# The filter network's third layer with its two halves on different partitions

**Profile.** The page is one execution under the profiler, slowest core; times in us unless marked ns, Lnnn a source line. Parts: engine busy times, 40 slices in busy tenths (PEclk is TensorE's granted clock), DMA queues, the critical chain, the costliest instruction groups (busy, mean ns, idle before and its releaser), DMA issues.

```text
span 2180.8 us, 27986 instructions
## 1 busy us (share of the span) xinstructions
PE 2171.8 (100%) x11714; PEld 1865.5 (86%) x11714; DVE 1306.2 (60%) x1613; ACT 1009.5 (46%) x1182; POOL 52.1 (2%) x76
## 2 busy tenths in 40 slices
PE   9999999999999999999999999999999999999999
PEld 8888888888888888888898889878888888888887
DVE  7868557776777775444655665456555555444445
ACT  6444446545545554333655444445433344334443
POOL 1030000000000000000001010000000000000000
PEclk9999999999999999999999999999999999999999
DMA  9655656555555555555566555546666665555552
GB/s 332 204 179 165 221 174 201 186 194 193 193 186 184 191 176 208 185 186 191 163 206 201 156 173 194 193 135 213 190 185 188 191 193 187 185 190 191 193 191 99
DMA packets 268718, 412.41 MB, mean 189 GB/s; under 512 B 6901, under 2 KB 246709, under 8 KB 249904
## 3 DMA queue, kind: packets, MB, share of 16 engines
q1 hardware_dynamic: 265152, 397.30, 55.7%
q0 software_dynamic: 2432, 11.74, 1.5%
q10 hardware_dynamic: 1008, 1.58, 0.2%
HBM read 408.48 MB, written 2.11 MB: 188 GB/s over the span
## 4 chain that ended last, share of the span: by engine, by line
PE 96%; DMA 1%; DVE 1%; ACT 1%; issue 0%; SPq 0%; DVEq 0%; ACTq 0%
PE bank L1422 34%; PE bank L1438 18%; PE bank L1467 11%; PE bank L1462 11%; PE bank L1463 11%; PE bank L1425 2%; PE bank L1426 2%; PE bank L1440 2%; DMA raw<-in_w_in 1%; PE bank L1318 1%; PE bank L1276 0%; ACT whi L420 0%; DVE M L1191 0%; PE bank L1345 0%; PE bank L1400 0%
## 5 line engine op out<-in xcount | busy, mean ns | idle before, releaser
L720 DVE TENSOR_TENSOR wlo<-raw,whi 128x2048 fp32r<-128x2048 f32 (+1 forms) x373 | 854.6, 2293 | 783.6 <-ACT whi L420 783.2
L420 ACT ACTIVATE whi<-raw 128x2048 fp32r<-128x2048 f32 (+1 forms) x373 | 714.0, 1916 | 794.3 <-PE bank L1467 436.4
L1422 PE MATMUL bank<-hh,whi 128*128 128x512 f32 x3392 | 823.6, 395 | 2.2 <-DVE hh L737 1.1
L1422 PEld LDWEIGHTS bank<-hh,whi 128*128 128x128 f32 x3392 | 625.6, 189 | 132.9 <-DVE hh L737 1.6
L1438 PEld LDWEIGHTS bank<-hh,wlo 128*128 128x128 f32 x3392 | 429.5, 188 | 18.0 <-DVE wlo L720 0.9
L1438 PE MATMUL bank<-hh,wlo 128*128 128x256 f32 x3392 | 434.9, 281 | 0.1
L1462 PE MATMUL bank<-whi,hh 128*128 128x512 f32 x1072 | 422.4, 394 | 0.0
L1463 PE MATMUL bank<-whi,hh 128*128 128x512 f32 x1072 | 421.2, 393 | 0.0
L1467 PE MATMUL bank<-wlo,hh 128*128 128x512 f32 x1072 | 270.3, 394 | 0.0
L1462 PEld LDWEIGHTS bank<-whi,hh 128*128 128x128 f32 x1072 | 201.5, 188 | 47.4 <-DVE M L788 0.2
L1467 PEld LDWEIGHTS bank<-wlo,hh 128*128 128x128 f32 x1072 | 201.3, 188 | 46.7
(11 more groups left out here) (233 smaller groups left out, 907.7 us busy)
## 6 DMA issues: line engine op xcount, KB each, us to landing
raw<-in_mlp_w SPq DMA_DIRECT2D x128, 1024.0 KB, 5.4
raw<-in_ffn_w_up SPq DMA_DIRECT2D x88, 1024.0 KB, 5.1
raw<-in_ffn_w_down SPq DMA_DIRECT2D x44, 1024.0 KB, 4.8
raw<-in_w_in SPq DMA_DIRECT2D x33, 1024.0 KB, 5.8
raw<-in_fox_w_in SPq DMA_DIRECT2D x32, 1024.0 KB, 5.4
raw<-in_fox_w_in SPq DMA_DIRECT2D x16, 1032.0 KB, 5.4
raw<-in_w_out SPq DMA_DIRECT2D x16, 1024.0 KB, 4.8
raw<-in_fox_w_out SPq DMA_DIRECT2D x16, 1024.0 KB, 4.7
```

The source lines that it names most:

```text
L420: e.activation(whi[i % RING][:, 0:n], raw[i % RAW][:, 0:n], ACT.Copy).then_inc(s_hi, 1)
L720: e.tensor_tensor(wlo[i % RING][:, 0:n], raw[i % RAW][:, 0:n], whi[i % RING][:, 0:n].bitcast(F), ALU.subtract).then_inc(s_lo, 1)
L1422: e.matmul(bank[b][:, :], wh[:, k, s], hh[:, kk, :], start=kk == 0, stop=False)
```

**Old kernel.**

| what | value |
|---|---|
| time, median of 3 runs | 2182.36 us (2182.2 to 2182.39) |
| the profiled execution | 2182.6 us, span 2180.8 us |
| TensorE matmuls busy | 2171.8 us (100% of the span) |
| VectorE busy | 1306.2 us (60%) |
| ScalarE busy | 1009.5 us (46%) |
| granted TensorE clock, mean | 0.999 |
| window 61.50 to 87.00 us: TensorE, VectorE, ScalarE busy | 25.50, 24.06, 12.48 us |
| share of TensorE in the chain that ended last | 96% |

**Reference program.**

```python
def implicit_filters(feat, t, w1, b1, fr1, w2, b2, fr2, w3):
    h = jnp.sin(f32(fr1) * (feat @ f32(w1) + f32(b1)))      # (256, 33) @ (33, 64)
    h = jnp.sin(f32(fr2) * (h @ f32(w2) + f32(b2)))         # (256, 64) @ (64, 64)
    h = h @ f32(w3)                                         # (256, 64) @ (64, 1536)
    ...
    decay = jnp.exp(-t * jnp.abs(deltas)[None, :])
    return h[:, :D_HYENA] * decay, h[:, D_HYENA:] * decay   # forward lags, backward lags
```

**Modification.** The third layer's weights are laid out as two stacks of 64 partitions: the forward lags' weights on partitions 0 to 63, those of the backward lags on 64 to 127. For that the hidden values must lie on both halves: the second layer's weight matrix is given twice side by side, so its matmul writes 128 partitions, and the sine behind it works on 128 partitions. The third layer's matmuls then take their 64 rows from one half or the other by turns, in the same order of banks as before.

```diff
-        w3 = M[0:64, 9728:11264]
+        w3 = view(9728, HY)
...
-        fa, fn, fh, fe = (M[0:64, 16896 + 256 * i:17152 + 256 * i] for i in range(4))
-        f1 = M[0:64, 17920:18048]
+        fa, fn, fh, fe = (view(16896 + 256 * i, 256) for i in range(4))
+        f1 = M[0:64, 17920:18112]
...
             def sine(n):
                 e.wait_ge(s_fa, n + 1)
-                e.activation(fe[:, :] if n else fh, fa, ACT.Sin).then_inc(s_sin, 1)
+                p = 64 + 64 * n
+                e.activation((fe if n else fh)[0:p, :], fa[0:p, :], ACT.Sin).then_inc(s_sin, 1)
...
-                e.tensor_scalar(fa, bank[b][0:64, 0:T], b_col, f_col, ALU.add, ALU.mult).then_inc(s_sine, 1)
+                e.tensor_scalar(a, bank[4 + layer][0:p, 0:T], col("filt", 2 * layer, p), col("filt", 2 * layer + 1, p), ALU.add, ALU.mult).then_inc(s_sine, 1)
...
-                        e.matmul(bank[5][0:64, 0:T], f1[:, 64:128], fh, start=True, stop=True).then_inc(s_fmm, 1)
+                        e.matmul(bank[5][:, 0:T], f1[:, 64:192], fh[0:64, :], start=True, stop=True).then_inc(s_fmm, 1)
...
                             for w, b in ((0, 4 + 2 * m), (1, 5 + 2 * m)):
-                                t = e.matmul(bank[b][:, 0:384], fe[:, m * P:m * P + P], w3[:, w * HY + n * 384:w * HY + n * 384 + 384],
+                                r = slice(64 * w, 64 * w + 64)
+                                t = e.matmul(bank[b][:, 0:384], fe[r, m * P:m * P + P], w3[r, n * 384:n * 384 + 384],
                                              start=True, stop=True)
...
+    rows64[64:128, 2:4] = rows64[0:64, 2:4]
...
-    filt = np.zeros((64, 128), np.float32)
+    filt = np.zeros((64, 192), np.float32)
     filt[0:33, 0:64] = g["hy_filt_w1"][0]
-    filt[:, 64:128] = g["hy_filt_w2"][0]
+    filt[:, 64:128] = filt[:, 128:192] = g["hy_filt_w2"][0]
...
+        "w3": np.concatenate([g["hy_filt_w3"][0][:, 0:HY], g["hy_filt_w3"][0][:, HY:2 * HY]]),
```

More of the change, by code:

```diff
@@ L800, in conv, with sine @@
                     e.scalar_tensor_tensor(dst[:, 0:T - 1], src[:, 1:T], ws[2], dst[:, 0:T - 1], ALU.mult, ALU.add).then_inc(s_cv2, 1)
[L802 to L807, removed]
-                e.tensor_scalar(fa, bank[b][0:64, 0:T], b_col, f_col, ALU.add, ALU.mult).then_inc(s_sine, 1)
+            def sine(layer):
+                at, p = 6 * layer, 64 + 64 * layer
+                a, k = fa[0:p, :], fn[0:p, :]
+                e.wait_ge(s_fmm, layer + 1)
+                e.tensor_scalar(a, bank[4 + layer][0:p, 0:T], col("filt", 2 * layer, p), col("filt", 2 * layer + 1, p), ALU.add, ALU.mult).then_inc(s_sine, 1)
                 e.wait_ge(s_sine, at + 1)
-                e.tensor_scalar(fn, fa, 1.0 / (2 * math.pi), MAGIC, ALU.mult, ALU.add).then_inc(s_sine, 1)
+                e.tensor_scalar(k, a, 1.0 / (2 * math.pi), MAGIC, ALU.mult, ALU.add).then_inc(s_sine, 1)
                 e.wait_ge(s_sine, at + 2)
-                e.tensor_scalar(fn, fn, -MAGIC, None, ALU.add).then_inc(s_sine, 1)
+                e.tensor_scalar(k, k, -MAGIC, None, ALU.add).then_inc(s_sine, 1)
                 for n, c in enumerate(TWO_PI):
                     e.wait_ge(s_sine, at + 3 + n)
-                    e.scalar_tensor_tensor(fa, fn, -c, fa, ALU.mult, ALU.add).then_inc(s_sine, 1)
+                    e.scalar_tensor_tensor(a, k, -c, a, ALU.mult, ALU.add).then_inc(s_sine, 1)
                 e.wait_ge(s_sine, at + 6)
-                e.tensor_scalar(fa, fa, 3.1415925, -3.1415925, ALU.min, ALU.max).then_inc(s_fa, 1)
+                e.tensor_scalar(a, a, 3.1415925, -3.1415925, ALU.min, ALU.max).then_inc(s_fa, 1)
             def filter3(n):
@@ L1011, in side @@
                     elif what == "angles":
-                        sine(4 + n, col("filt", 2 * n, 64), col("filt", 2 * n + 1, 64))
+                        sine(n)
                     elif what == "filter3":
@@ L1672 @@
         "x": g["x"][0].T.reshape(KD, P, T).transpose(1, 0, 2), "xt": g["x"][0].reshape(2, P, D).transpose(1, 0, 2),
-        "gf_row": g["norm_final"], "g1_row": ng[1], "g3_row": ng[3], "cols": packed, "filt": filt, "w3": g["hy_filt_w3"][0],
+        "gf_row": g["norm_final"], "g1_row": ng[1], "g3_row": ng[3], "cols": packed, "filt": filt,
+        "w3": np.concatenate([g["hy_filt_w3"][0][:, 0:HY], g["hy_filt_w3"][0][:, HY:2 * HY]]),
         "skip_row": g["hy_skip"][0].reshape(1, -1), "pool_w": g["pool_w"][0].transpose(1, 0, 2),
```

**Outcome.** The edit hardly moved the run time (-0.14%).

| what | before | after |
|---|---|---|
| time, median of 20 runs each | 2182.43 us (2182.02 to 2183.04) | 2179.43 us (2179.02 to 2180.2) |
| profiled execution, span | 2180.8 us | 2177.6 us |
| TensorE busy | 2171.8 us | 2169.0 us |
| DMA rate, 32 to 35 us | 268 GB/s | 416 GB/s |

The ratio is 0.9986, with a 95% interval of 0.998 to 0.9993: the kernel became 3.0 us, or 0.14%, faster. The ranges of the 20 runs do not touch.

A forecast was written before the change was run, and what follows sets the result against it. TensorE was taken to bound the kernel nearly everywhere; overlap was to save 2.1 us with five slots, 2.8 with four, or 0 to 1 with little, with VectorE taking nothing back. Forecast 2180.7 us, range 2179.4 to 2182.5.

The forecast's parts named there:

- Both bursts lie on the chain: Third layer's two bursts of four matmuls, 2.77 us each at 57.40 and 85.20, were said to lie on the chain of waits.
- Passes in order, overlapping only at a change of half, five slots instead of eight: 2.1 us: Third-layer bursts on TensorE: three of eight 0.346 us slots fall away, 1.0 us a burst, 2.1 us in all.
- the one in which little overlaps: Third-layer matmuls on TensorE: nothing overlaps, or pairs overlap only in part, for a gain of 0 to 1 us.
- The forecast's fuller case, 2.8 us: Third-layer bursts on TensorE: whole matmuls of the two halves overlap, leaving four slots, 2.8 us gained in all.
- An advance fits in VectorE's margins: Between and behind the third-layer bursts: nearly full VectorE leaves room for a 1.4 us advance, so the gain reaches the end.
- The reshaped load could hold a weight load back: Weight loads until 40.94 us: if the reshaped and enlarged loads held one back by 5 us, the end is about 2187 us.
- The second layer's doubling: Second layer going from 64 to 128 partitions: same cost per instruction, since time goes by the 256 columns.

**Why the prediction had the direction right and the size wrong.**

The forecast was 2180.7 us (2179.4 to 2182.5), within 0.2% of the kernel before; measured were 2179.43 us, 3.0 us less than before where 1.7 had been forecast. The time stands on the lower edge of the range, and the gain, 0.14%, is clear of the runs' scatter though under the 0.2%. Two terms were mis-sized: the overlap of the matmuls was weighed at 2.1 us or less and measured 2.6, and the new layout of the loads was put at nothing on the side of a gain and measured 0.3 to 0.5.

**The main cause.** The third layer's matmuls now stand side by side in TensorE. Each of its two bursts of eight passes fell from 2.77 us to 1.49 us on the chain that sets the end. With the overlap alone, and all loads as before (a kernel whose forward matmuls read rows 0 to 31 and whose backward ones read rows 32 to 63), the time was 2179.77 us, 2.6 us less than before.

**"Both bursts lie on the chain": right.** All that left them reached the end: 25.03 us lie between them in both kernels, and 2092.9 and 2092.8 us behind the second.

**"Passes in order, overlapping only at a change of half, five slots instead of eight: 2.1 us": wrong.** The forecast of 1.7 us lies between this case and the one in which little overlaps. A float32 matmul appears here as two passes, and whole matmuls on different halves ran together: four slots. The forecast's fuller case, 2.8 us, had the right mechanism; it took 0.346 us for a slot, the burst divided by eight, which has the start of the pipeline in it. A slot is 0.322 us, and 2 x 4 x 0.322 = 2.6 us, as measured. With the four matmuls issued forward, forward, backward, backward the burst stayed at 1.50 us and the time at 2179.24 us, so the two that run together need not be neighbours in the order. The Trainium skill, TensorE: Matmul & The Clock Gate, Part 3 (row/col tiling), says that matmuls on distinct row groups run at the same time and start within about 4 ns of each other. The trace agrees on the first, and has 6 to 7 ns between the starts of a pair, 13 ns in the other order.

**"An advance fits in VectorE's margins": right.** Behind the first burst TensorE waits for nothing over 0.15 us until 1451 us, although VectorE was busy 24.06 of the 25.50 us from 61.5 to 87 us before. The first wait behind it before, at 1455 us, is the same one and as long.

**"The reshaped load could hold a weight load back": the sign was wrong, and no term of the sum had the gain.** Until 41 us the kernel before waits on weight loads, and the old 64-partition load of the third layer's weights was among what slowed them: 268 GB/s from 32 to 35 us, against 416 with the load over 128 partitions. That load landed 7.2 us after its issue before and 6.0 after. With the new layout but all the third layer's matmuls on the same 64 rows, so that nothing overlaps, the kernel took 2181.93 us, 0.46 less than before; TensorE's waits of 0.66 us before unit 5 and of about 0.2 us at 55.24 us were gone in it. The forecast named this load as its main risk and priced only the case in which it holds the stream back more than the old one; that the old one was holding it back already had no term. That the load, and not the rest of the layout, gives the gain rests on the dip in its stretch. The Trainium skill, SBUF — State Buffer, section "Door 1: The DMA port swizzle", says that partitions 0 to 63 reach only 8 of the 16 ports through which DMAs write, and all 128 reach all of them. The dips of 268, 279 and 287 GB/s in the three kernels with the load on 64 partitions, and 411 to 416 GB/s in the three with it on 128, agree with it.

**The second layer's doubling: right to cost almost nothing.** Its matmul went from 0.64 to 0.70 us in the timeline, and its sine step on ScalarE took 0.42 us on 128 partitions as on 64.

**What to carry to other kernels.**

Several short contractions (64 rows or fewer) in a row on TensorE's chain are worth laying on different rows: the pass count is the same, the slots are half. Price them by the spacing of passes, not by the burst's mean. The order of issue did not change the burst here, but it did change when the engine that reads the results was told of the first ones. And look at what a new layout does to the loads: constants spread over all 128 partitions slowed the weight stream less than the same bytes on 64, and in a stretch that waits on loads this reaches the end.

**What the runs showed of the hardware.**

- Pairs of float32 passes on different rows start 6 to 7 ns apart, with 64 rows each and also with 32 rows each, and each keeps its length of 481 to 483 ns (585 to 587 for the first pair).
- The overlap looks past a neighbour: with two forward matmuls ahead of two backward ones the burst was 1.50 us as well. The third matmul began beside the first, but its counter rose only after the second had ended (57.883 us against 57.852).
- With a load of 384 KB on 64 partitions beside the weight stream the whole rate was 268 GB/s over 3 us, and 416 with the same load on 128, at an almost unchanged busy share of the DMA engines (1.05 and 1.01). A busy share near 1 does not say that the bytes move at full rate.
